# The first projection unit of a two-block transformer kernel: halves of x and of its weights transferred in turn, one half's high part made on VectorE, and its high pass run before the second half of x is turned

## The chip, the cores and the metric

The kernel runs on one core of one Trainium2 chip. The metric is the device time of one execution in microseconds; a comparison takes the median of several runs. A core has a matrix engine (TensorE, PE in the rows; its weight loads are PEld), two engines for elementwise work (VectorE, DVE, and ScalarE, ACT), GpSimd (POOL) and SyncE (SP), whose queue issues nearly all transfers here. Each engine works through its own instructions in order and waits on semaphores that the others raise.

## The reference

A sequence of 256 tokens with 1024 features goes through a first block (convolution beside neighbourhood attention, then a gated feed-forward part) and then through a second block of two layers. All of it is float32. What the change touches is the very first projection:

```python
def first_block(x, norm1_g, w_in, ...):
    h = rms_norm(x, norm1_g[l])
    z = h @ w_in[l]
    a, gate, q, k, v = jnp.split(z, splits, axis=-1)
    conv_out = conformer_conv(a, gate, dw_kernel[l], ...)
    ...
```

## The kernel before

Every float32 product is made of parts that TensorE takes in its fast float32 form (fp32r): a factor is split into a high part, the value rounded to that form (`whi` for weights, `uhi` for features), and a low part, the rest (`wlo`, `ulo`). A projection of one *unit* of weights is then a **high pass**, the high weights against the high and low features side by side (512 columns a matmul, `wide_high`), and a **low pass**, the low weights against the high features (256 columns). A unit is 1 MB of weights: 8 blocks of 128 input features by 256 output columns.

SyncE loads units into a ring of six raw buffers. ScalarE casts a unit to its high part (`split`, an activation with Copy that writes fp32r), VectorE subtracts for its low part (`split`, a tensor_tensor), TensorE multiplies. At the rate of the whole kernel these three run side by side, one unit behind the other.

At the start there is nothing to run beside. x comes with tokens on the partitions and has to be turned: two 128x128 transposes on TensorE for each of the 8 feature blocks f, into PSUM banks (`first_bank(f)`). ScalarE writes `uhi[:, f]` from the bank with the norm's gain (L1109), VectorE then `ulo[:, f]` (L1537). The gain comes from the parameters, a small transfer on ScalarE's queue that TensorE also turns (L706) before it starts on x. The row factor of the norm is applied later.

To start sooner, x and the first unit come in halves: x in columns 0 to 511 and 512 to 1023 (`x_in[0]`, `x_in[1]`, L445), the unit in feature blocks 0 to 3 and 4 to 7 (`half_in` L448, `landed[0]` L449). Its high and low parts are made by halves (`split_half` on ScalarE L1094 and on VectorE L1446; semaphores `half_hi`, `w_hi`, `half_lo`, `w_lo`), and TensorE's `first_features` runs high half 0, low half 0, high half 1, low half 1, eight matmuls each (L594 and L640). Before it, all 16 transposes of x run in one loop (L777 to L784), and ScalarE's loop over f casts a weight half after blocks 3 and 7.

Nothing plans the order: it is the order of the statements in each engine's program, and semaphore counts tie the programs together. After unit 0 come two small transposes of the convolution's taps (L711, L713), then unit 1 (L594 with sixteen matmuls, L601), and so on.

Of the kernel before, what the change touches and what calls it, by code (L numbers as in the profile page):

```python
# [19 lines left out]
ACT = mybir.ActivationFunctionType  # L20
# [119 lines left out]
def build(nc, d):  # L140
# [18 lines left out]
    with ExitStack() as ctx:  # L159
# [187 lines left out]
        def wlo_v(u, n=COLS):  # L347
            return wlo[:, u.buf, :].rearrange("p (k n) -> p k n", n=n)
# [85 lines left out]
        def _(sp):  # L434
# [5 lines left out]
                dst = raw[:, u.slot, 0:size].rearrange("p (k n) -> p k n", n=src.shape[-1])  # L440
                sp.dma_start(dst, src).then_inc(landed[u.slot], 16)

            for h in range(2):
                cs = slice(h * 512, h * 512 + 512)
                sp.dma_start(x[:, :, cs], d["x"][0].rearrange("(t p) n -> p t n", p=P)[:, :, cs]).then_inc(x_in[h], 16)  # L445
            first = w_in[:, :, A_COLS[0]:A_COLS[0] + COLS]
            into = raw[:, 0, :].rearrange("p (k n) -> p k n", n=COLS)
            sp.dma_start(into[:, 0:KD // 2, :], first[:, 0:KD // 2, :]).then_inc(half_in, 16)  # L448
            sp.dma_start(into[:, KD // 2:KD, :], first[:, KD // 2:KD, :]).then_inc(landed[0], 16)  # L449

            def shift_store(half):

# [102 lines left out]
        def _(pe):  # L555
# [36 lines left out]
            def wide_high(u, n, c, f):  # L592

                pe.matmul(col[2 * n + c][:], whi_v(u)[:, f, c * P:c * P + P], uhl[:, f, :], start=f == 0, stop=False)  # L594
# [30 lines left out]
                            turn_quarter(k, 3)  # L625
                wide_low(u, n)

            def first_features(u):

                for h in range(2):  # L630
                    pe.wait_ge((half_hi, w_hi)[h], 1)
                    for c in range(COLS // P):
                        for f in range(4 * h, 4 * h + 4):
                            if c == 0:
                                pe.wait_ge(u_lo, 2 * f + 2)
                            wide_high(u, 0, c, f)
                    pe.wait_ge((half_lo, w_lo)[h], 1)
                    for c in range(COLS // P):
                        for f in range(4 * h, 4 * h + 4):
                            mm = pe.matmul(col[c][:, 0:T], wlo_v(u)[:, f, c * P:c * P + P], uhl[:, f, 0:T],  # L640
                                           start=False, stop=f == KD - 1)
                mm.then_inc(used, 1)

            def rows_half(u, t, hi_in, lo_in, start, stop, between=None):

# [128 lines left out]
            pe.wait_ge(consts, 4)  # L774
            keep_warm(WARM_START)
            parameter_transposes()
            for f in range(KD):  # L777
                if f % 4 == 0:
                    pe.wait_ge(x_in[f // 4], 16)
                if f >= 6:  # L780
                    pe.wait_ge(u_lo, 2 * (f - 6) + 2)
                for t in range(NT):
                    tr = pe.transpose(first_bank(f)[:, t * P:t * P + P], x[:, t, f * P:f * P + P], ident[:])
                tr.then_inc(u_ps, 1)  # L784

            def first_scores():
                pe.wait_ge(wmask_ok, 5)
# [11 lines left out]
            for j in range(A_OUT):  # L799
                u = a_unit(j)  # L800
                if 2 <= j <= 4:
                    pe.wait_ge(a_sum, j - 1)
                if j == 6:
                    pe.wait_ge(a_sum, 4)
                if j == 8:
                    pe.wait_ge(evac, 1)
                if j == 2:
                    pe.wait_ge(kx_sb, 2)
                if j == 3:
                    pe.wait_ge(rb_sb, 1)  # L810
                if j == 0:
                    first_features(u)
                elif j < 4:
                    wide_features(u, j % 2)
                else:

                    n = j // 2 % 2
                    token_half(u, j % 2, col[2 * n:2 * n + 2], between=first_scores if j == A_OUT - 1 else None)
                if j == 0:
                    tap_transposes()  # L820
                if j == 1:
                    spread_rn(acc[3], 1)
                if j == 7 or j == 8:
                    n = j - 7
                    pe.wait_ge(qk_tok, n + 1)
                    if n:
                        pe.wait_ge(conv_sb, 2)
                    turn((qtok, ktok)[n], n)
                if j == 7:
                    pe.wait_ge(kst_ok, 1)  # L830
                    pe.wait_ge(shift_in, 16 * 2 * SHIFTS)
                    convolve(0)
                    convolve(1)
# [172 lines left out]
        def _(act):  # L1006
# [80 lines left out]
                act.activation(qg[:], col[0][:, G_QG:G_QG + 1], ACT.Copy, scale=SCALE).then_inc(par_sb, 1)  # L1087
                act.wait_ge(par_sb, 2)

            def split_half(h):  # L1090

                cs = slice(h * UNIT // 2, h * UNIT // 2 + UNIT // 2)
                act.wait_ge((half_in, landed[0])[h], 16)
                act.activation(whi[:, 0, cs], raw[:, 0, cs], ACT.Copy).then_inc((half_hi, w_hi)[h], 1)  # L1094

            def low_part(j):

# [9 lines left out]
            for f in range(KD):  # L1107
                act.wait_ge(u_ps, f + 1)
                act.activation(uhi[:, f, :], first_bank(f), ACT.Copy, scale=gcol[:, G_N1 + f:G_N1 + f + 1]).then_inc(u_hi, 2)  # L1109
                if f % 4 == 3:  # L1110
                    split_half(f // 4)
            split(a_unit(1))
            low_part(0)
            split(a_unit(2))
# [239 lines left out]
        def _(dve):  # L1354
# [176 lines left out]
            dve.memset(eps[:], EPS).then_inc(consts, 1)  # L1531
            dve.memset(ones[:], 1.0 / DA).then_inc(consts, 1)
            link(dve.memset(cu[:], 0.0))
            dve.wait_ge(par_sb, 2)
            for f in range(KD):
                dve.wait_ge(u_hi, 2 * f + 2)
# [417 lines left out]
```

## Time and profile before

| | us |
|---|---|
| median of 3 runs | 1033.51 (1033.33 to 1034.05) |
| span of the profiled execution | 1031.8 |
| PE busy | 1020.1 |
| VectorE busy | 736.1 |
| ScalarE busy | 553.8 |

The profiled execution's span is the time from its first to its last instruction; some 1.7 us of a run's time lie outside. Matmuls are pipelined: the next starts before the last has ended, so a group's time from the first start to the last end holds one instruction's tail, and the step from start to start is what one costs.

### The profile page before, as it was taken

The page shows a single profiled execution, that of the slowest core. Times are in us where ns is not written, and L with a number is a line of the kernel's source. Part 1 is how long each engine was busy: PE and PEld are TensorE (multiplying, and loading weights), DVE is VectorE, ACT ScalarE, POOL GpSimd, SP SyncE. Part 2 cuts the span into 40 slices and gives each one's busy share as a digit, 9 for nine tenths or more (in the row PEclk, how much of TensorE's full clock was granted, in tenths as well). Part 3 has the DMA queues.
Part 4 walks back from the last instruction along what each step waited for, and adds up shares of the span by engine and source line. Part 5 has one row for each costly group of instructions (what it writes and reads, how often), then busy time and mean ns, then how long its engine had stood idle before and what let it go on. Part 6 is the DMA issues. An engine that isn't in the chain of part 4 may idle for free.

```text
span 1031.8 us, 15486 instructions
## 1 busy us (share of the span) xinstructions
PE 1020.1 (99%) x5693; PEld 866.2 (84%) x5693; DVE 736.1 (71%) x1100; ACT 553.8 (54%) x718; POOL 82.9 (8%) x82
## 2 busy tenths in 40 slices
PE   8999999999999999999999999999999999999997
PEld 6866788888888888898888888888888988888886
DVE  5997776766676799877766565667998777655654
ACT  6566565444457545664643444475465646444444
POOL 1000000000001128000000000011380000000000
PEclk9999999999999999999999999999999999999999
DMA  9994256455466563266556644575532766565521
GB/s 315 257 273 134 94 191 217 164 203 180 138 222 210 166 196 104 83 238 231 170 197 204 204 163 152 186 232 167 173 103 83 260 209 198 179 214 184 177 87 41
DMA packets 130975, 185.69 MB, mean 180 GB/s; under 512 B 4170, under 2 KB 106208, under 8 KB 130912
## 3 DMA queue, kind: packets, MB, share of 16 engines
q1 hardware_dynamic: 130823, 184.84, 55.4%
q8 instruction: 36, 0.59, 0.2%
q14 instruction: 28, 0.22, 0.1%
q10 hardware_dynamic: 88, 0.04, 0.0%
HBM read 183.23 MB, written 2.15 MB: 180 GB/s over the span
## 4 chain that ended last, share of the span: by engine, by line
PE 93%; DVE 3%; ACT 1%; issue 1%; DMA 0%; ACTq 0%; DVEq 0%
PE wide L594 30%; PE wide L601 15%; PE acc L557 9%; PE acc L558 9%; PE acc L559 9%; PE wide L570 3%; PE wide L571 3%; PE wide L577 3%; PE wide L557 2%; PE wide L558 1%; PE wide L559 1%; PE acc L734 1%; PE acc L768 1%; DVE wlo L1361 1%; PE acc L755 1%
## 5 line engine op out<-in xcount | busy, mean ns | idle before, releaser
L1361 DVE TENSOR_TENSOR wlo<-raw,whi 128x2048 fp32r<-128x2048 f32 (+1 forms) x178 | 388.7, 2189 | 132.4 <-ACT whi L1014 131.1
L1014 ACT ACTIVATE whi<-raw 128x2048 fp32r<-128x2048 f32 (+1 forms) x178 | 321.9, 1819 | 56.2 <-PE acc L559 33.4
L594 PE MATMUL wide<-uhl,whi 128*128 128x512 f32 x1376 | 331.6, 392 | 0.0
L594 PEld LDWEIGHTS wide<-uhl,whi 128*128 128x128 f32 x1376 | 254.4, 188 | 54.2 <-issue 1.7
L601 PEld LDWEIGHTS wide<-uhl,wlo 128*128 128x128 f32 x1360 | 174.4, 191 | 6.6
L601 PE MATMUL wide<-uhl,wlo 128*128 128x256 f32 x1360 | 176.4, 283 | 0.0
L557 PE MATMUL acc<-whi,mhi 128*128 128x512 f32 x376 | 147.8, 393 | 0.5 <-DVE wlo L1361 0.5
L558 PE MATMUL acc<-wlo,mhi 128*128 128x512 f32 x376 | 146.8, 390 | 0.0
L559 PE MATMUL acc<-whi,mlo 128*128 128x512 f32 x376 | 146.4, 389 | 0.0
L559 PEld LDWEIGHTS acc<-whi,mlo 128*128 128x128 f32 x376 | 70.6, 188 | 15.1
L557 PEld LDWEIGHTS acc<-whi,mhi 128*128 128x128 f32 x376 | 70.8, 188 | 14.7 <-DVE wlo L1361 1.0
L558 PEld LDWEIGHTS acc<-wlo,mhi 128*128 128x128 f32 x376 | 70.8, 188 | 12.9
L1314 ACT ACTIVATE xn<-wide 128x512 f32<-128x512 f32 x32 | 19.1, 598 | 100.8 <-PE wide L601 100.8
L1212 ACT ACTIVATE mhi<-xn 128x512 fp32r<-128x512 f32 x43 | 27.2, 632 | 77.6 <-DVE xn L1804 49.3
L570 PE MATMUL wide<-whi,uhl 128*128 128x512 f32 (+1 forms) x176 | 67.0, 383 | 0.0
L571 PE MATMUL wide<-whi,uhl 128*128 128x512 f32 (+1 forms) x176 | 65.7, 375 | 0.0
L1803 DVE TENSOR_TENSOR xn<-wide,xn 128x512 f32<-128x512 f32 x32 | 22.1, 690 | 51.2 <-ACT xn L1314 51.2
L1665 DVE TENSOR_TENSOR mlo<-xn,mhi 128x512 fp32r<-128x512 f32 x43 | 29.7, 692 | 28.0 <-ACT mhi L1212 28.0
L369 POOL TENSOR_TENSOR rtmp<-qtok,rope 128x128 f32<-128x128 f32 x2 | 0.9, 464 | 602.4 <-ACT qtok L1073 602.4
L577 PE MATMUL wide<-wlo,uhl 128*128 128x512 f32 (+1 forms) x176 | 41.0, 375 | 0.0
L570 PEld LDWEIGHTS wide<-whi,uhl 128*128 128x128 f32 x176 | 33.1, 188 | 6.3 <-ACT whi L1014 0.7
L571 PEld LDWEIGHTS wide<-whi,uhl 128*128 128x128 f32 x176 | 33.1, 188 | 5.2
(264 smaller groups left out, 1115.7 us busy)
## 6 DMA issues: line engine op xcount, KB each, us to landing
raw<-in_w_in SPq DMA_DIRECT2D x49, 1024.0 KB, 5.4
raw<-in_w_mlp_up SPq DMA_DIRECT2D x32, 1024.0 KB, 5.5
raw<-in_w_mlp_down SPq DMA_DIRECT2D x32, 1024.0 KB, 4.9
raw<-in_w_gate SPq DMA_DIRECT2D x11, 1024.0 KB, 5.3
raw<-in_w_up SPq DMA_DIRECT2D x11, 1024.0 KB, 5.4
raw<-in_w_down SPq DMA_DIRECT2D x11, 1024.0 KB, 5.4
raw<-in_w_mix_out SPq DMA_DIRECT2D x8, 1024.0 KB, 5.5
raw<-in_w_out SPq DMA_DIRECT2D x4, 1024.0 KB, 8.4
```

The costliest lines, as they stand in the source:

```text
L557: pe.matmul(out, l_hi, r_hi, start=start, stop=False)
L558: pe.matmul(out, l_hi, r_lo, start=False, stop=False)
L559: return pe.matmul(out, l_lo, r_hi, start=False, stop=stop)
L570: pe.matmul(banks[t][:, 0:n], uhi[:, 4 * h + f, tok], wh[:, f, :], start=h == 0 and f == 0, stop=False)
L571: pe.matmul(banks[t][:, 0:n], ulo[:, 4 * h + f, tok], wh[:, f, :], start=False, stop=False)
L577: mm = pe.matmul(banks[t][:, 0:n], uhi[:, 4 * h + f, t * P:t * P + P], wl[:, f, :], start=False, stop=h == 1 and f == 3)
L594: pe.matmul(col[2 * n + c][:], whi_v(u)[:, f, c * P:c * P + P], uhl[:, f, :], start=f == 0, stop=False)
L601: mm = pe.matmul(col[2 * n + c][:, 0:T], wlo_v(u)[:, f, c * P:c * P + P], uhl[:, f, 0:T], start=False, stop=f == KD - 1)
L1014: act.activation(whi[:, u.buf, 0:size], raw[:, u.slot, 0:size], ACT.Copy).then_inc(w_hi, 1)
L1212: act.activation(mid(mhi, s), h.rearrange("p (c t) -> p c t", c=2), ACT.Copy).then_inc(ff_hi, 1)
L1361: dve.tensor_tensor(wlo[:, u.buf, 0:size], raw[:, u.slot, 0:size], whi[:, u.buf, 0:size].bitcast(F32), ALU.subtract).then_inc(w_lo, 1)
L1665: dve.tensor_tensor(mid(mlo, s), h.rearrange("p (c t) -> p c t", c=2), mid(mhi, s).bitcast(F32), ALU.subtract).then_inc(ff_lo, 1)
```

## The change

Three things change, all before unit 1.

1. The four transfers at the head of SyncE's queue go out as x half 0, weight half 0, x half 1, weight half 1. Before, both halves of x went first.
2. The high part of weight half 0 is made by VectorE (`tensor_copy`, which becomes a CAST), ahead of its loop over f and behind a wait on `half_in`. ScalarE keeps the cast of half 1 alone, now behind its whole loop over f.
3. TensorE turns feature blocks 0 to 3, runs high half 0, turns blocks 4 to 7, and then runs low half 0, high half 1, low half 1.

```diff
--- before.py
+++ after.py
@@ -440,13 +440,12 @@
                 dst = raw[:, u.slot, 0:size].rearrange("p (k n) -> p k n", n=src.shape[-1])
                 sp.dma_start(dst, src).then_inc(landed[u.slot], 16)
 
-            for h in range(2):
-                cs = slice(h * 512, h * 512 + 512)
-                sp.dma_start(x[:, :, cs], d["x"][0].rearrange("(t p) n -> p t n", p=P)[:, :, cs]).then_inc(x_in[h], 16)
             first = w_in[:, :, A_COLS[0]:A_COLS[0] + COLS]
             into = raw[:, 0, :].rearrange("p (k n) -> p k n", n=COLS)
-            sp.dma_start(into[:, 0:KD // 2, :], first[:, 0:KD // 2, :]).then_inc(half_in, 16)
-            sp.dma_start(into[:, KD // 2:KD, :], first[:, KD // 2:KD, :]).then_inc(landed[0], 16)
+            for h in range(2):
+                cs, ks = slice(h * 512, h * 512 + 512), slice(KD // 2 * h, KD // 2 * h + KD // 2)
+                sp.dma_start(x[:, :, cs], d["x"][0].rearrange("(t p) n -> p t n", p=P)[:, :, cs]).then_inc(x_in[h], 16)
+                sp.dma_start(into[:, ks, :], first[:, ks, :]).then_inc((half_in, landed[0])[h], 16)
 
             def shift_store(half):
 
@@ -625,21 +624,33 @@
                             turn_quarter(k, 3)
                 wide_low(u, n)
 
-            def first_features(u):
-
-                for h in range(2):
-                    pe.wait_ge((half_hi, w_hi)[h], 1)
-                    for c in range(COLS // P):
-                        for f in range(4 * h, 4 * h + 4):
-                            if c == 0:
-                                pe.wait_ge(u_lo, 2 * f + 2)
-                            wide_high(u, 0, c, f)
-                    pe.wait_ge((half_lo, w_lo)[h], 1)
-                    for c in range(COLS // P):
-                        for f in range(4 * h, 4 * h + 4):
-                            mm = pe.matmul(col[c][:, 0:T], wlo_v(u)[:, f, c * P:c * P + P], uhl[:, f, 0:T],
-                                           start=False, stop=f == KD - 1)
-                mm.then_inc(used, 1)
+            def turn_first(h):
+
+                pe.wait_ge(x_in[h], 16)
+                for f in range(4 * h, 4 * h + 4):
+                    if f >= 6:
+                        pe.wait_ge(u_lo, 2 * (f - 6) + 2)
+                    for t in range(NT):
+                        tr = pe.transpose(first_bank(f)[:, t * P:t * P + P], x[:, t, f * P:f * P + P], ident[:])
+                    tr.then_inc(u_ps, 1)
+
+            def first_high(u, h):
+
+                pe.wait_ge((half_hi, w_hi)[h], 1)
+                for c in range(COLS // P):
+                    for f in range(4 * h, 4 * h + 4):
+                        if c == 0:
+                            pe.wait_ge(u_lo, 2 * f + 2)
+                        wide_high(u, 0, c, f)
+
+            def first_low(u, h):
+
+                pe.wait_ge((half_lo, w_lo)[h], 1)
+                for c in range(COLS // P):
+                    for f in range(4 * h, 4 * h + 4):
+                        mm = pe.matmul(col[c][:, 0:T], wlo_v(u)[:, f, c * P:c * P + P], uhl[:, f, 0:T],
+                                       start=False, stop=f == KD - 1)
+                return mm
 
             def rows_half(u, t, hi_in, lo_in, start, stop, between=None):
 
@@ -774,14 +785,7 @@
             pe.wait_ge(consts, 4)
             keep_warm(WARM_START)
             parameter_transposes()
-            for f in range(KD):
-                if f % 4 == 0:
-                    pe.wait_ge(x_in[f // 4], 16)
-                if f >= 6:
-                    pe.wait_ge(u_lo, 2 * (f - 6) + 2)
-                for t in range(NT):
-                    tr = pe.transpose(first_bank(f)[:, t * P:t * P + P], x[:, t, f * P:f * P + P], ident[:])
-                tr.then_inc(u_ps, 1)
+            turn_first(0)
 
             def first_scores():
                 pe.wait_ge(wmask_ok, 5)
@@ -809,7 +813,11 @@
                 if j == 3:
                     pe.wait_ge(rb_sb, 1)
                 if j == 0:
-                    first_features(u)
+                    first_high(u, 0)
+                    turn_first(1)
+                    first_low(u, 0)
+                    first_high(u, 1)
+                    first_low(u, 1).then_inc(used, 1)
                 elif j < 4:
                     wide_features(u, j % 2)
                 else:
@@ -1087,11 +1095,10 @@
                 act.activation(qg[:], col[0][:, G_QG:G_QG + 1], ACT.Copy, scale=SCALE).then_inc(par_sb, 1)
                 act.wait_ge(par_sb, 2)
 
-            def split_half(h):
-
-                cs = slice(h * UNIT // 2, h * UNIT // 2 + UNIT // 2)
-                act.wait_ge((half_in, landed[0])[h], 16)
-                act.activation(whi[:, 0, cs], raw[:, 0, cs], ACT.Copy).then_inc((half_hi, w_hi)[h], 1)
+            def split_half():
+
+                act.wait_ge(landed[0], 16)
+                act.activation(whi[:, 0, UNIT // 2:UNIT], raw[:, 0, UNIT // 2:UNIT], ACT.Copy).then_inc(w_hi, 1)
 
             def low_part(j):
 
@@ -1107,8 +1114,7 @@
             for f in range(KD):
                 act.wait_ge(u_ps, f + 1)
                 act.activation(uhi[:, f, :], first_bank(f), ACT.Copy, scale=gcol[:, G_N1 + f:G_N1 + f + 1]).then_inc(u_hi, 2)
-                if f % 4 == 3:
-                    split_half(f // 4)
+            split_half()
             split(a_unit(1))
             low_part(0)
             split(a_unit(2))
@@ -1531,6 +1537,8 @@
             dve.memset(eps[:], EPS).then_inc(consts, 1)
             dve.memset(ones[:], 1.0 / DA).then_inc(consts, 1)
             link(dve.memset(cu[:], 0.0))
+            dve.wait_ge(half_in, 16)
+            dve.tensor_copy(whi[:, 0, 0:UNIT // 2], raw[:, 0, 0:UNIT // 2]).then_inc(half_hi, 1)
             dve.wait_ge(par_sb, 2)
             for f in range(KD):
                 dve.wait_ge(u_hi, 2 * f + 2)
```

On TensorE, from the turn of x to the taps; before (transposes are the rows with ident and x, high passes those with uhl and whi, low passes those with uhl and wlo):

```order
L706 MATMUL wide<-ident,grow 128x86
L783 MATMUL acc<-ident,x 128x128 x8
L783 MATMUL wide<-ident,x 128x128 x4
L783 MATMUL acc<-ident,x 128x128 x4
L594 MATMUL wide<-uhl,whi 128x512 x8
L640 MATMUL wide<-uhl,wlo 128x256 x8
L594 MATMUL wide<-uhl,whi 128x512 x8
L640 MATMUL wide<-uhl,wlo 128x256 x8
L711 MATMUL acc<-ident,krow 128x128
```

and in the change:

```order
L717 MATMUL wide<-ident,grow 128x86
L634 MATMUL acc<-ident,x 128x128 x8
L593 MATMUL wide<-uhl,whi 128x512 x8
L634 MATMUL wide<-ident,x 128x128 x4
L634 MATMUL acc<-ident,x 128x128 x4
L651 MATMUL wide<-uhl,wlo 128x256 x8
L593 MATMUL wide<-uhl,whi 128x512 x8
L651 MATMUL wide<-uhl,wlo 128x256 x8
L722 MATMUL acc<-ident,krow 128x128
```

High half 0 has moved up between the eight transposes of blocks 0 to 3 and the eight of blocks 4 to 7; low half 0 stays behind all transposes.

On VectorE, from its constants to unit 1's low part; before (uhl from a bank, gcol and uhl is a low part of u, wlo a low part of weights):

```order
L1533 MEMSET cu 128x1148
L1537 SCALAR_TENSOR_TENSOR uhl<-acc,gcol,uhl 128x256 x4
L1446 TENSOR_TENSOR wlo<-raw,whi 128x1024
L1537 SCALAR_TENSOR_TENSOR uhl<-wide,gcol,uhl 128x256 x2
L1537 SCALAR_TENSOR_TENSOR uhl<-acc,gcol,uhl 128x256 x2
L1446 TENSOR_TENSOR wlo<-raw,whi 128x1024
L1361 TENSOR_TENSOR wlo<-raw,whi 128x2048
```

and in the change:

```order
L1539 MEMSET cu 128x1148
L1541 CAST whi<-raw 128x1024
L1545 SCALAR_TENSOR_TENSOR uhl<-acc,gcol,uhl 128x256 x4
L1452 TENSOR_TENSOR wlo<-raw,whi 128x1024
L1545 SCALAR_TENSOR_TENSOR uhl<-wide,gcol,uhl 128x256 x2
L1545 SCALAR_TENSOR_TENSOR uhl<-acc,gcol,uhl 128x256 x2
L1452 TENSOR_TENSOR wlo<-raw,whi 128x1024
L1367 TENSOR_TENSOR wlo<-raw,whi 128x2048
```

A CAST of half a unit stands ahead of the first four low parts of u.

On ScalarE, from the parameters to unit 1's high part; before (uhl from a bank and gcol is a high part of u, whi from raw a high part of weights):

```order
L1087 ACTIVATE qg<-wide 128x1
L1109 ACTIVATE uhl<-acc,gcol 128x256 x4
L1094 ACTIVATE whi<-raw 128x1024
L1109 ACTIVATE uhl<-wide,gcol 128x256 x2
L1109 ACTIVATE uhl<-acc,gcol 128x256 x2
L1094 ACTIVATE whi<-raw 128x1024
L1014 ACTIVATE whi<-raw 128x2048
```

and in the change:

```order
L1095 ACTIVATE qg<-wide 128x1
L1116 ACTIVATE uhl<-acc,gcol 128x256 x4
L1116 ACTIVATE uhl<-wide,gcol 128x256 x2
L1116 ACTIVATE uhl<-acc,gcol 128x256 x2
L1101 ACTIVATE whi<-raw 128x1024
L1022 ACTIVATE whi<-raw 128x2048
```

The cast between the high parts of blocks 3 and 4 is gone; the second one stands where it stood, behind block 7.

## Rows read from the trace of the kernel before

**Rows 1.** The page, engines' busy time, share of the span, instructions:

```profile
PE 1020.1 (99%) x5693; PEld 866.2 (84%) x5693; DVE 736.1 (71%) x1100; ACT 553.8 (54%) x718; POOL 82.9 (8%) x82
```

**Rows 2.** Waits of PE, whole span: who waited for whom, us in total, times, longest:

```profile
PE wide L706 <- DMA grow<-in_params: 1.6, 1, 1.6
...
PE acc L722 <- DVE qtok L1569: 0.9, 1, 0.9
```

**Rows 3.** Timeline to 9.5 us: start, us, engine, line, operation, count, idle before:

```profile
2.37 0.15 PEld L701 LDWEIGHTS wide<-zeros 128*128 128x128 bf16 x1 [0.27 <-issue]
...
3.22 0.15 PEld L701 LDWEIGHTS wide<-zeros 128*128 128x128 bf16 x1 [0.28 <-issue]
...
6.11 1.92 PE L783 MATMUL acc<-ident,x 128*128 128x128 f32 x8
...
6.87 1.73 ACT L1109 ACTIVATE uhl<-acc,gcol 128x256 fp32r<-128x256 f32 x4 [0.21 <-PE acc L783]
7.49 1.69 DVE L1537 SCALAR_TENSOR_TENSOR uhl<-acc,gcol,uhl 128x256 fp32r<-128x256 f32 x4 [4.99 <-ACT uhl L1109]
...
7.81 1.06 PE L783 MATMUL wide<-ident,x 128*128 128x128 f32 x4
...
8.59 1.06 ACT L1094 ACTIVATE whi<-raw 128x1024 fp32r<-128x1024 f32 x1
8.67 1.06 PE L783 MATMUL acc<-ident,x 128*128 128x128 f32 x4
```

**Rows 4.** Timeline from 9.5 to 20 us:

```profile
9.56 0.82 ACT L1109 ACTIVATE uhl<-wide,gcol 128x256 fp32r<-128x256 f32 x2
...
9.70 2.11 PE L594 MATMUL wide<-uhl,whi 128*128 128x512 f32 x8
...
10.98 1.07 ACT L1094 ACTIVATE whi<-raw 128x1024 fp32r<-128x1024 f32 x1
...
11.65 1.12 PE L640 MATMUL wide<-uhl,wlo 128*128 128x256 f32 x8
...
12.60 2.00 PE L594 MATMUL wide<-uhl,whi 128*128 128x512 f32 x8
13.12 1.92 ACT L1014 ACTIVATE whi<-raw 128x2048 fp32r<-128x2048 f32 x1 [1.06 <-DMA raw<-in_w_in]
...
15.39 0.27 PE L711 MATMUL acc<-ident,krow 128*128 128x128 f32 x1
...
15.80 3.92 PE L594 MATMUL wide<-uhl,whi 128*128 128x512 f32 x16
...
19.55 2.07 PE L601 MATMUL wide<-uhl,wlo 128*128 128x256 f32 x16
```

**Rows 5.** Transfers of lines L445 and L448: issues (first and last start), issue to landing:

```profile
L445 SPq DMA_DIRECT2D x<-in_x x2: 445/454/462, 0.7 to 1.3; - x2
...
DMA to landing us min/median/max: 4.9/5.4/5.8
...
L448 SPq DMA_DIRECT2D raw<-in_w_in x1: 470/470/470, 1.8 to 1.8; - x1
...
DMA to landing us min/median/max: 6.8/6.8/6.8
```

**Rows 6.** DVE by line and shape: count, busy us, mean ns, idle before:

```profile
L1537 DVE SCALAR_TENSOR_TENSOR uhl<-acc,gcol,uhl 128x256 fp32r<-128x256 f32 x6 | 2.6, 477 | 5.0 <-ACT uhl L1109 5.0
...
L1446 DVE TENSOR_TENSOR wlo<-raw,whi 128x1024 fp32r<-128x1024 f32 x2 | 2.4, 1218 | 0.5 <-ACT whi L1094 0.5
...
L1744 DVE COPY y<-y 128x128 f32<-128x128 f32 x2 | 0.5, 227 | 0.1
...
L1722 DVE COPY lg<-gcol 128x28 f32 x2 | 0.4, 177 | 2.6 <-issue 2.6
```

**Rows 7.** The chain that ended last: start, us, what:

```profile
19.72 1.92 PE wide L601 x16
21.64 0.02 issue
21.66 0.02 ACT vtok L1101
```

**Rows 8.** Timeline at 56 us:

```profile
56.15 1.09 PE L722 MATMUL acc<-ident,qtok 128*128 128x128 f32 x8 [0.89 <-DVE qtok L1569]
```

## The prediction

> **What bounds the kernel now.** I read the page's busy times first, then the waits of TensorE over the whole span, then the timeline of the first 16 us, where the edit lies, and last the chain of work that ended last, to see whether a shift there reaches the end. The busy row gives PE 99% of the span [rows 1], and the waits of PE hold 1.6 us for the parameters' transfer at the very start and behind it 0.9 us as the longest [rows 2]. So the kernel is a queue of matmuls with hardly a hole. What matters is when the first ones run and whether the edit opens holes.
>
> In the stretch of the edit PE has no hole either. Released by the parameters' transfer, it turns x with sixteen transposes from 6.11 on, every 0.21 us, to 8.67 + 4 x 0.21 = 9.5, without a pause, and then the first unit's passes run: high half 0 at 9.70, low half 0 at 11.65, and at 15.39 the next work (L711) begins [rows 3, 4]. The one hole is some 0.2 us before 9.70, where PE waits for ScalarE's cast of the first weight half, 8.59 to 9.65 [rows 3, 4]. The edit's whole possible gain in this stretch is therefore that hole and the slow first step of the pass behind it (2.11 us for eight, printed from the first start to the last end, against 2.00 for the second such pass at 12.60), so 0.2 to 0.4 us. The first transposes cannot move: the parameters' transfer releases them, and the edit leaves it alone.
>
> The start-to-start time of equal instructions shows TensorE's clock there. Two steps of the warm-up matmuls, 512 columns each, take 3.22 - 2.37 = 0.85 us by their weight loads, so 0.43 each, and a transpose takes (7.81 - 6.11) / 8 = 0.213 us [rows 3]. From 15.80 on 512 columns step by (19.55 - 15.80) / 16 = 0.234 us [rows 4], and eight equal transposes later are over 1.09 us after the first one's start [rows 8]; eight steps are then 1.0 us at most. So the engine is at the 1.2 GHz level up to about 9.6 us and at 2.4 GHz behind it; what it did before the rise was to work without pause from 6.11.
>
> **The change part by part.**
>
> *Transfers.* The four halves go out as x, weights, x, weights on the same queue. The first three land at 0.7 + 4.9 = 5.6, 1.3 + 5.8 = 7.1 and 1.8 + 6.8 = 8.6 us [rows 5], in the order of issue and 1.5 us apart. The first weight half takes the second place: 7.2 us, as its own step was 1.5. The second half of x takes the third, 8.6. It is needed only at 10.8 (below), so its delay is hidden by the first high pass with 2 us to spare. Nothing behind the four moves; unit 1's weights land as before, 13.1.
>
> *The cast on VectorE.* One cast of 128x1024 is added on VectorE, and one activation of 1.06 us goes from ScalarE [rows 3]. No cast from SBUF to this type on VectorE is in the trace. Its two copies between SBUF tiles took 177 ns for 28 columns and 227 for 128, so 0.5 ns a column, which for 1024 gives 0.227 + 896 x 0.0005 = 0.68 us; the other end is the two-operand instruction with the same output, 1.22 us [rows 6]. I take 0.68, since a cast has one operand as the copies have; below 0.68 nothing suggests a price. It runs 7.2 to 7.9. Queued behind its wait on VectorE are the four low parts of u (L1537), which began at 7.49 [rows 3]; TensorE waits for them. One takes 0.48 us [rows 6], so they step by (1.69 - 0.48) / 3 = 0.40 and now end at 8.3, 8.7, 9.1 and 9.5, against 7.97 to 9.18 before. (An engine's next instruction starts some 0.08 us before the printed end of the last, so the first runs 7.8 to 8.3.) ScalarE's high parts, done by 8.60 [rows 3], are not what is late.
>
> *First high half ahead of the second turn.* TensorE is through with the four first columns' transposes at 6.11 + 8 x 0.213 = 7.8 and would go on at once with the next in the old order. Now it stands until 8.3, a new hole of 0.5 us. The first four matmuls start with each low part, at 8.3, 8.75, 9.2 and 9.6 (at the slow level each needs 0.43 us, which is about the step of the low parts, so the two limits coincide). The other four go at 0.234 us from 9.85 and the pass is through at 10.8. Then eight transposes in 1.0 us: 10.8 to 11.8. Here the edit returns something: these eight cost 1.7 us at the slow level, since they now lie behind the rise.
>
> *What is late next: ScalarE's second half.* In the old order ScalarE had the transposes of the second half of x ready while it cast the first weights, and its four high parts ran from 9.56 and the second cast from 10.98 to 12.05 [rows 4]. Now it sits idle from 8.6. The first of the four can start when two transposes have ended; that took 6.87 - 6.11 = 0.76 us at the slow level [rows 3], and I take 0.5 at the fast one: 11.3. From the first of the four to the second cast is 10.98 - 9.56 = 1.42 us, and the cast is 1.07 [rows 4]: 12.7, 13.8. This cast still stands behind all four in program order, though its data land 1.5 us behind the second half of x, at about 10.1, and with the first cast gone ScalarE has nothing else to do between 8.6 and 11.3. TensorE meanwhile does low half 0 (its factor is ready at 9.4 + 1.2 = 10.6) for 12.60 - 11.65 = 0.95 us [rows 4], to 12.75, and then waits for 13.8: a second hole of 1.05 us. High half 1 takes 11.65 - 9.70 = 1.95 us, to 15.75, and low half 1 another 0.95, to 16.7; VectorE's second low half, 13.8 + 1.2 = 15.0, is in time.
>
> *Sum.* L711 starts at 16.7 in place of 15.39: 1.3 us later. In terms of holes: 0.5 us ahead of the first pass and 1.05 ahead of the second come in and 0.3 goes out; in between, the four low parts set the pace until the rise, which the old order spent on transposes at the slow level, and the two about even out.
>
> *One rule on the transposes.* The rows show that from 6.11 to the rise at about 9.6 us TensorE did nothing but the sixteen transposes of x [rows 3]. The Trainium skill, TensorE: Matmul & The Clock Gate, Part 4: PE-mode transpose, holds that transposes do not count as activity in the way matmuls do; here the trace disagrees. By that rule the half-speed stretch would depend on the matmuls of the first pass alone, and in the new order, which has them 1.4 us earlier, the rise would come no later than in the old.
>
> *Does it reach the end?* The next passes shift whole. Unit 1's cast on ScalarE moves from 13.12 to 13.8 and ends at 15.7, TensorE needs it at 17.1; hidden. The chain that ended last leaves TensorE behind unit 1's low pass for ScalarE's copy L1101 at 21.66 [rows 7], runs on through casts and VectorE, and comes back to TensorE with the 0.9 us wait at 56.15 [rows 2, 8]. So the later holes hang on TensorE's own end of unit 1 and move with it; they take nothing up. The rest of the span is TensorE's queue.
>
> The profiled span is 1031.8 us and the median of the runs 1033.5, so 1.7 us lie outside. 1031.8 + 1.3 = 1033.1, and 1033.5 + 1.3 = **1034.8 us**.
>
> **The rivals.**
>
> *A. The rise of the clock is put off (slower).* TensorE now pauses 0.5 us at 7.8, before the rise. Should it stay at 1.2 GHz through the whole first high pass, the pass takes 8 x 0.43 = 3.4 us, to 11.75 in place of 10.8: 1.0 later, and all behind it. Should the level last through the second turn as well, its eight transposes take 1.7 us in place of 1.0: 1.7 later. I take 1.2, nearer to the first: 1034.8 + 1.2 = 1036.0 us. It decides once the rise comes later than about 9.9. For it: the only rise in the rows followed unbroken work, and the warm-up matmuls with the pause of 1.6 us behind them brought none [rows 2, 3]. Against it: the pause is 0.5 us, and TensorE is at work for all the rest. The Trainium skill, TensorE: Matmul & The Clock Gate, Part 1: The HAM clock gate, says that the slow clock is the default and sustained activity releases it; the trace agrees as far as it goes, and no row shows what a short pause does.
>
> *B. The delay is taken up downstream (no change).* If the 0.9 us wait at 56.15 hung on VectorE's own load or on a transfer and not on unit 1's end, the shift would eat into it: 1034.8 - 0.9 = 1033.9. Against it speaks the chain, which leaves TensorE for ScalarE at 21.66 [rows 7].
>
> *C. The edit works as its order suggests (slightly faster).* If the holes did not open (low parts at no delay, second cast early), the 0.2 to 0.4 us of idle would go: 1033.2. Against it: ScalarE's second cast cannot start before its four high parts, and these not before the second turn. For a gain beyond 0.2% (2.07 us) I find no source at all.
>
> *D. The edit doesn't do what it says.* If the first weight half landed third after all, at 8.6, the cast would end at 9.3 and all would be 1.4 us later than forecast: 1036.2. The landings in order of issue [rows 5] speak against it.
>
> *The dear cast* (1.22 us) is no rival but an end of the forecast: low parts 0.54 later, of which the rise gives a little back, 0.45 at the end: 1035.3.
>
> **How the numbers follow.** A measurement of this kernel can tell about 0.2%, 2.07 us, from no change. The forecast with its own ends (1034.3 to 1035.4) has 0.68 and counts as no change. A has 0.14 and D 0.03: slower. B has 0.08 and C 0.04: no change. The remaining 0.03 I leave to a gain whose source I can't name. That makes faster 0.03, same 0.80, slower 0.17. The range reaches from B's side, a little below it, 1033.8, to A and D, 1036.2; it leaves out C and the far end of A.
>
> **What would show it.** In the new profile: the cast on VectorE at about 7.2 and 0.7 us long (1.2 says the dear end); eight transposes, then a hole to 8.3, then the first high pass to 10.8 (to 11.7: A, to be seen in steps of 0.43 us all through); the second turn over in 1.1 us (1.9: A); ScalarE idle to about 11.3; a second hole on TensorE of about 1 us named after ScalarE's cast of the second half; L711 at 16.7; the wait at 56.15 still near 0.9 us, at 57.4 (smaller by the shift: B). The prediction is wrong if L711 starts before 15.8 or after 17.2.

## The result and the profile after

The changed kernel takes 1036.55 us (median of 12 runs, 1034.77 to 1037.14), the kernel before 1033.76 (12 runs, 1033.33 to 1034.25). The ratio is 1.0024 with a 95% interval of 1.0017 to 1.0032: 2.8 us **slower**, where 1.3 us were forecast and 1036.2 was the upper end. By the prediction's own measure, 0.2% or 2.07 us, that lies just beyond no change, and the interval reaches a little below it. The single times tell more than the median: four of the twelve lie from 1034.8 to 1035.7, the other eight from 1036.5 to 1037.1. The twelve runs of before have no such groups.

The profiled execution has a span of 1034.9 us in place of 1031.8, and is one of the slower kind. Its timeline in the stretch of the edit (start, us, engine, line, operation, shapes, count, idle before and what ended it; L634 are the transposes, L593 the high passes, L651 the low ones, L722 the taps):

```profile
6.11 1.91 PE L634 MATMUL acc<-ident,x 128*128 128x128 f32 x8
...
7.32 0.69 DVE L1541 CAST whi<-raw 128x1024 fp32r<-128x1024 f32 x1 [4.82 <-DMA raw<-in_w_in]
7.92 1.66 DVE L1545 SCALAR_TENSOR_TENSOR uhl<-acc,gcol,uhl 128x256 fp32r<-128x256 f32 x4
...
8.55 3.75 PE L593 MATMUL wide<-uhl,whi 128*128 128x512 f32 x8 [0.53 <-DVE uhl L1545]
...
12.10 1.05 PE L634 MATMUL wide<-ident,x 128*128 128x128 f32 x4
...
12.83 0.90 ACT L1116 ACTIVATE uhl<-wide,gcol 128x256 fp32r<-128x256 f32 x2 [4.24 <-PE wide L634]
12.95 0.88 PE L634 MATMUL acc<-ident,x 128*128 128x128 f32 x4
...
13.58 1.20 PE L651 MATMUL wide<-uhl,wlo 128*128 128x256 f32 x8
...
14.41 1.06 ACT L1101 ACTIVATE whi<-raw 128x1024 fp32r<-128x1024 f32 x1
...
15.52 2.11 PE L593 MATMUL wide<-uhl,whi 128*128 128x512 f32 x8 [0.74 <-ACT whi L1101]
...
17.47 1.11 PE L651 MATMUL wide<-uhl,wlo 128*128 128x256 f32 x8
...
18.42 0.27 PE L722 MATMUL acc<-ident,krow 128*128 128x128 f32 x1
```

Against [rows 3, 4]: the taps' first transpose is at 18.42 in place of 15.39, 3.0 us later, and the span is 3.1 us longer, so nearly all of it arises here. (The rest of the span is the same throughout: from the taps' first transpose to its end it takes 1016.3 to 1016.7 us in all fourteen profiles here, the experiments' included.) Three places are to be seen. TensorE stands from 7.8 to 8.55. The first high pass then takes 3.75 us for eight matmuls; the second, of the same shape, takes 2.11, and so did the first one before [rows 4]. And TensorE stands again ahead of 15.52, for ScalarE's cast.

The waits of PE over the whole span (who for whom, us in total, times, longest), beside [rows 2]:

```profile
PE wide L717 <- DMA grow<-in_params: 1.6, 1, 1.6
...
PE acc L733 <- DVE qtok L1577: 1.2, 1, 1.2
PE wide L593 <- ACT whi L1101: 0.7, 1, 0.7
...
PE wide L593 <- DVE uhl L1545: 0.5, 1, 0.5
```

Two new waits of 0.7 and 0.5 us, both forecast, and none of the old ones has shrunk: the one behind unit 5 (L722 before, L733 now) grew from 0.9 to 1.2. Waits do not account for 3 us. The rest is in the length of the first pass: the row behind it starts 3.55 us later, so a step is 0.44 us, about the 0.43 of the warm-up matmuls at the 1.2 GHz level [rows 3]. In starts, the hole at 7.8 adds 0.7 us, the pass 1.6 (8.55 to 12.10 in place of 9.70 to 11.65) and the hole ahead of 15.52 another 1.0; the old hole ahead of 9.70 and the second turn, at full clock by its end, give back 0.2 each.

### The profile page after: what moved, and what is told of

It reads as the page before. It is cut to its first block, busy times and chain, and to the rows that moved or that the text cites. A ratio compares the mean times of both kernels' runs of the same rounds, so it can differ in the third digit from the quotient of the medians.

```text
span 1034.9 us, 15486 instructions
## 1 busy us (share of the span) xinstructions
PE 1021.7 (99%) x5693; PEld 867.2 (84%) x5693; DVE 737.1 (71%) x1101; ACT 552.8 (53%) x717; POOL 82.9 (8%) x82
## 4 chain that ended last, share of the span: by engine, by line
PE 93%; DVE 3%; ACT 2%; issue 1%; DMA 0%; ACTq 0%; DVEq 0%
PE wide L593 30%; PE wide L600 15%; PE acc L556 9%; PE acc L557 9%; PE acc L558 9%; PE wide L569 3%; PE wide L570 3%; PE wide L576 3%; PE wide L556 2%; PE wide L557 1%; PE wide L558 1%; PE acc L745 1%; PE acc L779 1%; DVE wlo L1367 1%; PE acc L766 1%
## 5 line engine op out<-in xcount | busy, mean ns | idle before, releaser
L593 PE MATMUL wide<-uhl,whi 128*128 128x512 f32 x1376 | 333.3, 394 | 1.3 <-ACT whi L1101 0.7
L593 PEld LDWEIGHTS wide<-uhl,whi 128*128 128x128 f32 x1376 | 255.4, 189 | 56.0 <-issue 1.7
```

## The experiments

The theory to be tested, P: the edit makes TensorE stand at 7.8 us, ahead of the rise of its clock; the rise then comes late in most executions, and the first high pass, which the edit has moved into that stretch, runs at half speed. Against it: K, that the kind of the work or chance puts the rise off; and O, that the new order alone costs all of it. The kernel before was timed 33 times beside e1 to e4 and 33 times beside e5 to e8, with medians of 1033.74 and 1033.75. The change was not timed again beside e1 to e8; where they are set against it, its times are those above.

The clock is read below from the steps: eight transposes take 1.9 us at 1.2 GHz and 1.0 at 2.4, a high pass of eight 3.75 and 2.0 to 2.1 from first start to last end.

### The pause filled (e1)

```diff
                 if j == 0:
+                    keep_warm(2, col[3])
                     first_high(u, 0)
```

In program order the line stands right behind the turn of the first half, so the two matmuls are issued where TensorE would wait for the first low part.

> The changed kernel with two warm-up matmuls of zeros (512 columns, into an idle PSUM bank) between the first turn and high half 0, where TensorE stood idle from 7.8 to 8.55 us; nothing else differs. Theory P (the pause ahead of the rise puts the rise of TensorE's clock off, from about 9.6 to 13.5 us): with the pause filled the steps fall from 0.43 to 0.23 us at about 9.7 again, the taps' transposes start at about 16.9 in place of 18.4, and the median is 1034.9 us or so, 1.6 under the change. Rival K (it is the kind of the work: 512-column passes in place of transposes put it off, or plain chance): the rise stays near 13.5, the taps start at 18.5 and the median stays at 1036.5.

Measured: 1035.55 us (11 runs, 1034.94 to 1036.52), 1.0018 times before (1.0009 to 1.0027). The timeline of TensorE:

```profile
6.03 1.92 PE L634 MATMUL acc<-ident,x 128*128 128x128 f32 x8
7.74 1.06 PE L712 MATMUL wide<-zeros 128*128 128x512 bf16 x2
8.49 2.84 PE L593 MATMUL wide<-uhl,whi 128*128 128x512 f32 x8
...
17.11 0.27 PE L722 MATMUL acc<-ident,krow 128*128 128x128 f32 x1
```

With two matmuls of no use in the pause the pass takes 2.84 us in place of 3.75, the clock having risen within it, and the taps come 1.3 us sooner. The median falls by 1.0 us to 1035.55 and the group at 1036.5 to 1037.1 is gone but for one run. The work around is the same as in the change, so its kind alone does not put the rise off. Chance, the other half of K, is not ruled out by the profile: e9 below, the change with nothing filled in, has its taps at 17.17. What speaks for P is the share of slow times, eight of twelve in the change and one of eleven here. The median is not the 1034.9 that P gave; what is left is more than forecast for the order.

### The same pause in the old order, short and longer (e2, e8)

```diff
                 if f % 4 == 0:
                     pe.wait_ge(x_in[f // 4], 16)
+                if f == 4:
+                    pe.wait_ge(u_lo, 4)
```

The edit of e8 waits for 6 in place of 4, one low part more.

> The kernel before with one wait more: TensorE starts on feature block 4 only when the low part of block 1 is there (about 8.4 us), a pause of 0.6 us at the place where the change has one; order, transfers and engines are those of before. Theory P: the rise is put off to about 13.5, transposes and the first high pass run at 0.21 and 0.43 us a step until then, the taps start at about 17.3 in place of 15.4 and the median is 1035.5 or more. Rival K: the rise stays at about 9.7; only the pause itself is paid, less the 0.2 us of idle that stood ahead of the first high pass: taps at 15.8, median 1034.1.

> The kernel before with TensorE's pause between the two turns made longer than in e2_pause: it waits for the low part of block 2 (8.9 us, a pause of about 1.1 us in place of 0.7). Theory P (a pause ahead of the rise puts the rise off once it is long enough): in the old order too the rise comes at about 13.5, first high pass in steps of 0.43 us, taps at 17.6 or later, median 1035.6. Rival K (only in the changed order is the rise late): rise at about 9.7, taps at 16.0, the pause paid less 0.2, median 1034.7.

Measured: 1034.51 us for e2 (1033.75 to 1035.17; ratio 1.0008, 0.9999 to 1.0017) and 1035.70 for e8 (1034.50 to 1036.09; 1.0016, 1.0007 to 1.0025). TensorE's timelines, e2 first, with ScalarE's cast of the first weight half:

```profile
8.54 1.09 PE L785 MATMUL wide<-ident,x 128*128 128x128 f32 x4 [0.49 <-DVE uhl L1539]
...
8.82 1.06 ACT L1096 ACTIVATE whi<-raw 128x1024 fp32r<-128x1024 f32 x1 [0.19 <-DMA raw<-in_w_in]
...
9.93 2.11 PE L594 MATMUL wide<-uhl,whi 128*128 128x512 f32 x8
...
15.62 0.27 PE L711 MATMUL acc<-ident,krow 128*128 128x128 f32 x1
```

and e8:

```profile
8.76 1.09 PE L785 MATMUL wide<-ident,x 128*128 128x128 f32 x4 [0.88 <-DVE uhl L1539]
...
10.35 3.29 PE L594 MATMUL wide<-uhl,whi 128*128 128x512 f32 x8
...
17.22 0.27 PE L711 MATMUL acc<-ident,krow 128*128 128x128 f32 x1
```

(The number in brackets counts from the end of the last instruction; from step to step the pauses are 0.7 and 1.1 us.) In e2 P was wrong as I had put it: the rise came in time, with the taps 0.2 us later than before, even sooner than the 15.8 of K. The cast, held by its weights' transfer to 8.82 in place of 8.59, is 0.2 us later too, so not even that is surely the pause's. But the profiled run, 1033.75, is the fastest of the eleven; the median is 0.8 us above before, with an interval that just takes in no change. In e8 the rise came within the first high pass, at about 13, and the taps are 1.8 us later than before (P had 17.6 or later, K 16.0). Eight of e8's eleven runs lie from 1035.3 to 1036.1 and three at 1034.5 to 1034.7: two groups as in the change, made in the old order by a wait alone. So the longer pause does put the rise off, with the order, transfers and engines of before; the short one did not in the profiled run.

### The clock up before the first turn (e3, e6)

```diff
-WARM_START = 6
+WARM_START = 10
```

in the changed kernel (e3) and in the kernel before (e6).

> The changed kernel with ten warm-up matmuls at the very start in place of six, so that TensorE is at work from 1.5 to 5.8 us and hardly stands before the parameters come; nothing else differs. Theory P: the clock has risen before or at about the first turn, so the later pause costs only itself; the first turn takes 0.9 to 1.0 us, first high pass paced by the low parts from 8.4 to 10.7, taps at 16.5 to 16.8, median 1034.6 (the price of the order alone, +1.0 to 1.3 over before). Rival O (the order alone costs 2.8 us, the clock nothing): median 1036.5.

> The kernel before with ten warm-up matmuls in place of six; nothing else differs. Theory: the clock rises at about 7 us, the sixteen transposes are through by 8.3 in place of 9.5, but the first high pass still waits for ScalarE's cast at 9.65, so taps at 15.2 to 15.4 and the median stays within 0.3 us of before, 1033.5 to 1033.7: in the old order the level of the clock ahead of 9.6 us is worth nothing. Rival (the level sets the old order's time too): taps at 14.2, median 1032.6.

Measured: 1035.63 us for e3 (1035.15 to 1037.13; ratio 1.0020, 1.0011 to 1.0029) and 1033.60 for e6 (1033.20 to 1034.27; 0.9997, 0.9988 to 1.0006). TensorE in e3:

```profile
6.09 1.52 PE L634 MATMUL acc<-ident,x 128*128 128x128 f32 x8
8.60 2.51 PE L593 MATMUL wide<-uhl,whi 128*128 128x512 f32 x8 [0.99 <-DVE uhl L1545]
...
14.00 2.12 PE L593 MATMUL wide<-uhl,whi 128*128 128x512 f32 x8 [1.06 <-ACT whi L1101]
...
16.90 0.27 PE L722 MATMUL acc<-ident,krow 128*128 128x128 f32 x1
```

Here the clock rises within the first turn, and the change is seen with the order alone: the first pass at the pace of the low parts (2.51 us), the hole of 1.06 us for ScalarE's cast, taps at 16.90. That is 1.5 us behind before, where 1.3 were forecast, and 1.5 us ahead of the profiled change. So between these two executions the 3.0 us are half the order and half the clock, and O falls. (The profiled run of e3, 1035.15, is its fastest. The median is 1.9 us above before, and three of the eleven runs lie at 1036.3 and more; no profile shows what held those.)

TensorE in e6:

```profile
5.98 1.04 PE L783 MATMUL acc<-ident,x 128*128 128x128 f32 x8
...
9.75 2.12 PE L594 MATMUL wide<-uhl,whi 128*128 128x512 f32 x8 [1.19 <-ACT whi L1094]
...
15.45 0.27 PE L711 MATMUL acc<-ident,krow 128*128 128x128 f32 x1
```

The old order gains nothing from an early rise: its turns end a good microsecond sooner and the first pass still waits for ScalarE's cast. That fits the close times of before: a clock that is up ahead of 9.6 us is worth nothing there.

### ScalarE's second cast earlier (e4, e5)

```diff
                 act.activation(uhi[:, f, :], first_bank(f), ...).then_inc(u_hi, 2)
-            split_half()
+                if f == 3:
+                    split_half()
```

in the change (e4) and in the change with ten warm-ups (e5).

> The changed kernel with ScalarE's cast of weight half 1 ahead of its high part of feature block 4 in place of behind block 7, so that it runs at about 10.1 to 11.1 us while ScalarE stood idle. Theory: the hole on TensorE ahead of high half 1 (14.6 to 15.5) closes, since that pass is then held only by the low parts of blocks 4 to 7; taps at 17.5 in place of 18.4, median 1035.6, 0.9 under the change; the rise of the clock stays at about 13.5. Rival (the hole is not the cast's but the low parts' or the clock's): taps at 18.4, median 1036.5.

> The changed kernel with ten warm-up matmuls and with ScalarE's cast of weight half 1 ahead of feature block 4: both holes' causes touched. Theory: with the clock up at about 7 us and the hole ahead of high half 1 gone, what is left is the pace of the four low parts: taps at 15.9 (16.9 with ten warm-ups alone), median 1034.6, about 1.0 under the ten warm-ups alone (1035.63). Rival (the hole hides other waits, the low parts of blocks 4 to 7 above all): taps at 16.5 or later, median 1035.2.

Measured: 1035.84 us for e4 (1034.15 to 1036.83; 1.0016, 1.0007 to 1.0025), 1034.25 for e5 (1033.65 to 1035.32; 1.0002, 0.9993 to 1.0012). TensorE in e4, where the parameters landed 0.5 us later than in the first profile of the change:

```profile
6.61 1.91 PE L634 MATMUL acc<-ident,x 128*128 128x128 f32 x8
9.05 3.75 PE L593 MATMUL wide<-uhl,whi 128*128 128x512 f32 x8 [0.52 <-DVE uhl L1546]
...
15.14 2.02 PE L593 MATMUL wide<-uhl,whi 128*128 128x512 f32 x8
...
17.95 0.27 PE L722 MATMUL acc<-ident,krow 128*128 128x128 f32 x1
```

and in e5:

```profile
8.30 2.51 PE L593 MATMUL wide<-uhl,whi 128*128 128x512 f32 x8 [0.78 <-DVE uhl L1546]
...
12.88 2.51 PE L593 MATMUL wide<-uhl,whi 128*128 128x512 f32 x8 [0.25 <-DVE uhl L1546]
...
16.19 0.27 PE L722 MATMUL acc<-ident,krow 128*128 128x128 f32 x1
```

The hole ahead of the second high pass is the cast's: in e4 no wait stands there, and from the first transpose to the taps it takes 17.95 - 6.61 = 11.34 us in place of 12.31, 1.0 less, as forecast. In e5 the pass is held a little by the low parts instead and takes 2.51 us; the taps are 0.7 us sooner than in e3, not 1.0, and lie between the 15.9 of the theory and the 16.5 of its rival. With both causes mended the change can't be told from before, though its taps are still 0.8 us later and its median 0.5 above.

### The second turn in between (e7)

The changed kernel with ten warm-ups, where each of the first four matmuls of high half 0 is followed by the two transposes of one block of the second half:

```diff
+                pe.wait_ge(x_in[1], 16)
+                for f in range(4):
+                    pe.wait_ge(u_lo, 2 * f + 2)
+                    wide_high(u, 0, 0, f)
+                    for t in range(NT):
+                        g = f + 4
+                        tr = pe.transpose(first_bank(g)[:, t * P:t * P + P], x[:, t, g * P:g * P + P], ident[:])
+                    tr.then_inc(u_ps, 1)
+                for f in range(4):
+                    wide_high(u, 0, 1, f)
...
-                    first_high(u, 0)
-                    turn_first(1)
+                    first_mixed(u)
```

> The changed kernel with ten warm-up matmuls, and the second turn not behind high half 0 but in between: after each of its first four matmuls the two transposes of one block of the second half, so that they stand where TensorE waits for the low parts. Theory (the pace of the low parts leaves room, and ScalarE's high parts of blocks 4 to 7 are late only because the turn is): the turn is through at 10.1, ScalarE's second cast ends at 11.8, no hole ahead of high half 1, taps at 14.9 to 15.2, median 1033.3, 0.2 to 0.5 under the kernel before. Rival (VectorE's queue holds the pass all the same): taps at 16 or later, median 1034.5.

Measured: 1033.56 us (1033.09 to 1035.69; ratio 1.0000, 0.9991 to 1.0009).

```profile
5.67 1.04 PE L634 MATMUL acc<-ident,x 128*128 128x128 f32 x8
...
10.23 1.17 PE L593 MATMUL wide<-uhl,whi 128*128 128x512 f32 x4
11.23 1.11 PE L665 MATMUL wide<-uhl,wlo 128*128 128x256 f32 x8
12.18 2.00 PE L593 MATMUL wide<-uhl,whi 128*128 128x512 f32 x8
...
14.98 0.27 PE L736 MATMUL acc<-ident,krow 128*128 128x128 f32 x1
```

No hole from the mixed pass to the taps, at 14.98. That is 0.4 us sooner than before, but the first turn began 0.4 us sooner too (5.67 in place of 6.11), so the order gains nothing: from the first transpose to the taps it takes 9.31 us, 9.28 before, and 10.81 in e3. The 1.5 us of e3 are gone: the place of the second turn, with the cast that follows it, was the cost of the order, and the rival falls. Eight of the eleven runs are at 1033.1 to 1033.8, three at 1035.3 to 1035.7, and the median can't be told from before.

### The same programs profiled again (e9 to e12)

> The changed kernel itself, profiled once more. Its twelve times lie in two groups, four from 1034.8 to 1035.7 and eight from 1036.5 to 1037.1. Theory (each execution's rise of the clock comes either at about 9.7 to 10.1 or at about 13.5, and that is the difference): span 1033.2 to 1033.6 with taps at 16.9 to 17.1 where the rise is early, 1034.9 with taps at 18.4 where it is late, nothing in between but by some tenths. Rival (the groups come from something else): the rise at 13.5 each time and taps at 18.4 whatever the span.

> The changed kernel itself, profiled a third time, with the same expectations: rise early, span 1033.2 to 1033.6, taps at 16.9 to 17.1; or rise late, span 1034.9, taps at 18.4.

> The changed kernel itself, profiled a fourth time, with the same expectations: rise early, span 1033.2 to 1033.6, taps at 16.9 to 17.1; or rise late, span 1034.9, taps at 18.4.

> The kernel before, profiled once more. Theory (work without a pause ahead of the rise makes it come at about 9.7 in every execution): rise between 9.3 and 10.2, taps at 15.4 to 15.6, span 1031.7 to 1032.2. Rival (the rise is drawn anew whatever the work, and the profile of before was lucky): rise at 13 or so and taps at 17.

Measured, spans: 1033.7, 1034.3 and 1032.9 us for the change, 1032.0 for before. One time each: 1035.54, 1036.15, 1034.79 and 1033.92. The first turn, the first pass and the taps in e9:

```profile
6.48 1.92 PE L634 MATMUL acc<-ident,x 128*128 128x128 f32 x8
...
8.85 2.54 PE L593 MATMUL wide<-uhl,whi 128*128 128x512 f32 x8 [0.46 <-DVE uhl L1545]
...
17.17 0.27 PE L722 MATMUL acc<-ident,krow 128*128 128x128 f32 x1
```

in e11, where the parameters came 0.6 us sooner than in the first profile:

```profile
5.50 1.92 PE L634 MATMUL acc<-ident,x 128*128 128x128 f32 x8
...
7.91 2.77 PE L593 MATMUL wide<-uhl,whi 128*128 128x512 f32 x8 [0.49 <-DVE uhl L1545]
...
16.46 0.27 PE L722 MATMUL acc<-ident,krow 128*128 128x128 f32 x1
```

and in e10, first the stretches (start and end, length, busy time of PE, PEld, DVE, ACT and POOL with their instructions, then the granted clock, the DMA share and GB/s), then the rows:

```profile
4.80:8.10 3.30, 1.17 (x9) 0.93 (x9) 0.90 (x2) 1.77 (x6) 0.00 (x0) 1.00 1.02 351
8.20:11.50 3.30, 3.07 (x7) 2.47 (x8) 2.39 (x5) 0.01 (x1) 0.00 (x0) 0.50 1.10 340
```

```profile
6.04 1.04 PE L634 MATMUL acc<-ident,x 128*128 128x128 f32 x8
...
8.43 3.54 PE L593 MATMUL wide<-uhl,whi 128*128 128x512 f32 x8 [1.35 <-DVE uhl L1545]
...
17.75 0.27 PE L722 MATMUL acc<-ident,krow 128*128 128x128 f32 x1
```

In e9 and e11 the rise came early in the first pass, with the taps at 17.17 and 16.46: the faster group, as expected, if not within its tenths. e10 was not foreseen, and its time lies between the groups: there the clock was up through the first turn (1.04 us for eight transposes), TensorE was at work for 1.17 of the 3.30 us that the first row shows and stood for 1.35 us ahead of the pass, and the clock fell. The first pass ran at a granted clock of 0.50. So the theory of two moments is too narrow. None of the three lies in the upper group, so its share, eight of twelve at first, is not well known, and neither is what e1 took from it. What holds in all four profiles of the change is that the length of the first pass (2.54, 2.77, 3.54, 3.75 us) and the way from first transpose to taps (10.7, 11.0, 11.7, 12.3) go together.

The second profile of before:

```profile
5.91 1.04 PE L783 MATMUL acc<-ident,x 128*128 128x128 f32 x8
...
9.65 2.11 PE L594 MATMUL wide<-uhl,whi 128*128 128x512 f32 x8 [1.16 <-ACT whi L1094]
...
15.34 0.27 PE L711 MATMUL acc<-ident,krow 128*128 128x128 f32 x1
```

Here the clock was up by the first turn, against the 9.7 that I expected in every execution, and the taps came at 15.34 all the same. So in the old order too the moment of the rise varies, and these two profiles don't show it in their times. The pause of 1.16 us at full clock here, and of 1.19 in e6, brought no fall as e10's did. Nor is the old order always safe: one of the 33 runs beside e5 to e8 took 1036.19 us, and the single one beside these profiles 1036.10. No profile of them was taken, so what held them is open.

## Why the prediction was wrong

**The transfers: right.** The four halves land in the order of issue, at about 5.6, 7.3, 8.6 and 10.1 us; the cast starts at 7.32 where 7.2 was forecast.

**The cast: right.** 0.69 us where 0.68 was taken from the two small copies [rows 6]; the dear end of 1.22 fell. The Trainium skill, VectorE: DVE Perf Modes, The perf-mode tier table, has a float32 copy between SBUF tiles at twice the rate of a two-operand instruction, and the trace comes near it, for a copy that also converts to fp32r: 0.69 against 1.22 us for the same output, 1.8 times.

**The first hole: right, 0.2 us short.** TensorE started high half 0 at 8.55, not 8.3: 0.1 from the landing to the cast, and 0.14 from the low part's end to the matmul, which I had left out.

**The second hole: right.** 1.06 us in e3 where 1.05 was forecast, and e4 shows that it is the cast's place behind block 7.

**The sum for the order: 1.3 forecast, 1.5 measured** by the taps in e3.

**The clock: this step failed.** The sum let the level "about even out", with the rise at about 9.6 in both orders. I had named the late rise as rival A, at 0.14 and 1.2 us. It cost 1.5 us in the profiled execution (18.42 against 16.90 in e3), since the level lasted through the pass and through most of the second turn, and by their times seven more of the twelve runs were like it. The range ended at 1036.2 because A was priced near its cheap end; with the whole 1.7 and the order's 1.5 it would have reached 1033.5 + 3.2 = 1036.7, beyond the median.

What I overlooked stood in the rows of before. The old order has only transposes ahead of 9.7, and the first pass waits for ScalarE's cast; e6 and e12 show that it comes out the same when the clock is up before the transposes as when it rises behind them. The edit takes the 512-column pass, the dearest work of the stretch, out of that cover, and puts a pause in front of it besides. One profile of before could not tell me that its moment of rise was one of several; the close times of its runs I took for a steady clock. Nor did the pause behind the warm-up matmuls, which I counted for A, mean that they bring no rise: in e10 and e12 the same six stood ahead of a first turn at full clock.

**The delay reaches the end: right.** 3.0 us at the taps, 3.1 in the span; the later waits took nothing up (the one behind unit 5 grew from 0.9 to 1.2 us), so rival B fell. C fell with the two holes, D with the landings.

**What stays open.** Why the moment differs between executions of one program isn't settled. A longer pause makes a late rise likelier in the old order (e8 against e2); that the shorter one does so in the new order rests on the times of e1 against those of the change. The clock can also fall again behind a pause (e10). No run here sets the moment itself. The Trainium skill, TensorE: Matmul & The Clock Gate, Part 1: The HAM clock gate, says that the moment varies by some 0.5 us from run to run; between the profiles of one program here it varies by far more: before 6 us in e12 and at about 9.6 in the first profile of before; before 6 us in e10 and at about 13.5 in the first profile of the change.

## What to carry to other kernels

Work at the start of a kernel runs at a clock that one profile does not fix; before moving dear matmuls forward into that stretch, ask what the old order hid there, and price the move with the whole of it at the slow level. With a pause of some 0.7 us ahead of the rise the profiled change lost twice its length to the clock, and with two useless matmuls in it the median was 1.0 us lower; in the old order the same pause cost 0.8 us in the median, if anything, and one of 1.1 us cost 2.0. When a half is sent ahead on one engine, walk through what the other engines still do in the old order: ScalarE's second cast stayed behind blocks that now came late, and that was a microsecond.

## What the runs showed of the hardware

The same program, profiled four times, ran its first high pass in 2.54, 2.77, 3.54 and 3.75 us; the low parts that feed it took 1.65 or 1.66 us for four each time, so the difference is TensorE's clock. The clock fell from 2.4 to 1.2 GHz in e10, where TensorE stood for 1.35 us behind the first turn; pauses of 1.16 us in e12 and 1.19 in e6 brought no fall. And in the kernel before the full clock was there behind sixteen transposes with no other matmuls among them [rows 3, 4].
